# Sample states of a gated linear attention layer: their update moved from TensorE and VectorE to Pool

## The edit

Pool makes the new states. The 16 value rows go to a DRAM tensor `vd` and come back one row and two heads at a time, repeated over all 128 partitions (`vb`). The keys are transposed on TensorE and copied by ScalarE to `kT`, so that a key is a column of per-partition scalars. For each state Pool scales the old state by `aT` in place, scales `vb` by `kT` into `kv`, adds the two and issues the store. The outer products on TensorE, VectorE's `kms` and its updates are gone. The load of a later state is issued three states ahead, behind the store of the present one.

```diff
@@ -60,6 +60,7 @@
     x1d = nc.dram_tensor("x1d", [TOK + NS, 1024], F32, kind="Internal").ap()
+    vd = nc.dram_tensor("vd", [NS, 1024], BF16, kind="Internal").ap()
     ud = nc.dram_tensor("ud", [8, 128, 8, 256], BF16, kind="Internal").ap()
@@ -158,9 +159,11 @@
     oms = snr[:NS].rearrange("s a n -> s (a n)")
-    kms = [sb("kms%d" % i, [16, 512], BF16, esG) for i in range(2)]
+    vb = sb("vb", [128, 2, 256], BF16, esG)
+    kv = sb("kv", [128, 2, 256], F32, esG)
+    kT = sb("kT", [128, 4, 16], F32, esG)
     vS = sb("vS", [16, 1024], BF16, esG)
-    kS = sb("kS", [16, 512], BF16, esG)
+    kS = omTf[:NS, 512:1024]
     aT = sb("aT", [128, 4, 16], F32, esG)
@@ -273,9 +276,6 @@
             r5(("la", t + 1))
-        if t < 8:
-            r5(("pd", 4 * t))
-            r5(("pd", 4 * t + 1))
         if t == 0:
@@ -296,9 +296,6 @@
         r5(("g0", t))
-        if t < 8:
-            r5(("pd", 4 * t + 2))
-            r5(("pd", 4 * t + 3))
         if t == 9:
@@ -423,6 +420,9 @@
             sp_x(t)
+        for n in range(2):
+            sp.wait_ge(*is_read(("v%d" % n, 16)))
+        sp.dma_start(out=vd, in_=vS[:]).then_inc(S("vd_out"), 16)
         sp.wait_ge(*is_read(("us", 0)))
@@ -542,9 +542,42 @@
     def pool_s0(j):
         if j >= 4:
...
         pool.dma_start(out=s0b[j % 4], in_=D["sgla"][j // 2, 2 * (j % 2):2 * (j % 2) + 2].rearrange("h d v -> d h v")).then_inc(S("s0_dma%d" % (j % 4)), 16)
+    def pool_vb(j):
+        if j >= 1:
+            pool.wait_ge(S("pool_kv"), 2 * j)
+        s, hh = divmod(j, 2)
+        pool.dma_start(out=vb[:].rearrange("p h v -> p (h v)"), in_=vd[s:s + 1, 512 * hh:512 * (hh + 1)].broadcast_to([128, 512])).then_inc(S("vb_in"), 16)
+    def pool_state(j):
+        s, hh = divmod(j, 2)
+        if j == 0:
+            pool.wait_ge(*is_read(("pt", 16)))
+            pool.wait_ge(S("act_kT"), 1)
+        pool.wait_ge(S("s0_dma%d" % (j % 4)), 32 * (j // 4) + 16)
+        pool.wait_ge(S("act_s0f"), j + 1)
+        st = s0b[j % 4]
+        for i in range(2):
+            h = 2 * hh + i
+            pool.tensor_scalar(out=st[:, i, :], in0=st[:, i, :], scalar1=aT[:, h, s:s + 1], scalar2=None, op0=ALU.mult).then_inc(S("pool_decay"), 1)
+        pool.wait_ge(S("vb_in"), 16 * j + 16)
+        if j >= 1:
+            pool.wait_ge(S("pool_state"), j)
+        for i in range(2):
+            h = 2 * hh + i
+            pool.tensor_scalar(out=kv[:, i, :], in0=vb[:, i, :], scalar1=kT[:, h, s:s + 1], scalar2=None, op0=ALU.mult).then_inc(S("pool_kv"), 1)
+        if j < 31:
+            pool_vb(j + 1)
+        pool.wait_ge(S("pool_decay"), 2 * j + 2)
+        pool.wait_ge(S("pool_kv"), 2 * j + 2)
+        pool.tensor_tensor(out=st, in0=st, in1=kv[:], op=ALU.add).then_inc(S("pool_state"), 1)
+        pool.wait_ge(S("pool_state"), j + 1)
+        pool.dma_start(out=D["glas"][j // 2, 2 * (j % 2):2 * (j % 2) + 2].rearrange("h d v -> d h v"), in_=st).then_inc(S("s0_dma%d" % (j % 4)), 16)
@@ -568,11 +601,12 @@
             pool_s0(j)
+        pool.wait_ge(S("vd_out"), 16)
+        pool_vb(0)
         for j in range(32):
-            pool.wait_ge(*is_read(("pd", j)))
-            pool.dma_start(out=D["glas"][j // 2, 2 * (j % 2):2 * (j % 2) + 2].rearrange("h d v -> d h v"), in_=s0b[j % 4]).then_inc(S("s0_dma%d" % (j % 4)), 16)
-            if j < 28:
-                pool_s0(j + 4)
+            pool_state(j)
+            if 1 <= j < 29:
+                pool_s0(j + 3)
         pool.wait_ge(S("dve_oms"), 2)
@@ -812,12 +846,6 @@
         s, hh = divmod(j, 2)
-        pe.wait_ge(S("dve_kms"), s + 1)
-        pe.wait_ge(*is_free(("pd", j)))
-        for i in range(2):
-            h = 2 * hh + i
-            mm = pe.matmul(bk(("pd", j))[:, i * 256:(i + 1) * 256], kms[s % 2][:, h * 128:(h + 1) * 128], vS[:, h * 256:(h + 1) * 256], start=True, stop=True)
-        mm.then_inc(*fills(("pd", j)))
         pe.wait_ge(S("act_s0f"), j + 1)
@@ -851,7 +879,10 @@
         for h in range(4):
-            mm = pe.transpose(bkb(("pt2", 16))[:, h * 16:(h + 1) * 16], qS[:, h * 128:(h + 1) * 128], identb[:16, :16])
+            pe.transpose(bkb(("pt2", 16))[:, h * 16:(h + 1) * 16], qS[:, h * 128:(h + 1) * 128], identb[:16, :16])
+        pe.wait_ge(*is_read(("k", 16)))
+        for h in range(4):
+            mm = pe.transpose(bkb(("pt2", 16))[:, 64 + h * 16:64 + (h + 1) * 16], kS[:, h * 128:(h + 1) * 128], identb[:16, :16])
         mm.then_inc(*fills(("pt2", 16)))
@@ -1187,6 +1218,7 @@
         act.wait_ge(*is_full(("pt2", 16)))
+        act.copy(out=kT[:].rearrange("p h s -> p (h s)"), in_=bkb(("pt2", 16))[:, 64:128]).then_inc(S("act_kT"), 1)
         act.copy(out=qT[:].rearrange("p h s -> p (h s)"), in_=bkb(("pt2", 16))[:, 0:64]).then_inc(*reads_out(("pt2", 16)))
@@ -1497,22 +1529,6 @@
-    def dve_kms(s):
-
-        if s >= 2:
-            dve.wait_ge(*is_full(("pd", 2 * s - 3)))
-        dve.tensor_scalar(out=kms[s % 2][:], in0=kS[:], scalar1=identf[:NS, s:s + 1], scalar2=None, op0=ALU.mult).then_inc(S("dve_kms"), 1)
-
-    def dve_state(j):
-        s, hh = divmod(j, 2)
-        dve.wait_ge(*is_full(("pd", j)))
-        dve.wait_ge(S("act_s0f"), j + 1)
-        for i in range(2):
-            h = 2 * hh + i
-            ins = dve.scalar_tensor_tensor(out=s0b[j % 4][:, i, :], in0=s0b[j % 4][:, i, :], scalar=aT[:, h, s:s + 1],
-                                           in1=bk(("pd", j))[:, i * 256:(i + 1) * 256], op0=ALU.mult, op1=ALU.add)
-        ins.then_inc(*reads_out(("pd", j)))
-
     def dve_P2():
@@ -1534,9 +1550,6 @@
         dve.tensor_tensor(out=qaT[:], in0=qT[:], in1=aT[:], op=ALU.mult).then_inc(S("dve_qaT"), 1)
-        dve.wait_ge(*is_read(("k", 16)))
-        dve_kms(0)
-        dve_kms(1)
         dve_tqk(0)
@@ -1548,9 +1561,6 @@
                 dve_h1(t - 2)
-            if t < 8:
-                dve_state(4 * t)
-                dve_state(4 * t + 1)
             if t == 8:
@@ -1574,9 +1584,6 @@
                 dve_xn1(16)
-            if t < 8:
-                dve_state(4 * t + 2)
-                dve_state(4 * t + 3)
             if t in (10, 11):
@@ -1596,9 +1603,6 @@
             dve_out(t, 1)
-            if t < 7:
-                dve_kms(2 * t + 2)
-                dve_kms(2 * t + 3)
```

## The computation

```
S_t = diag(a_t) S_{t-1} + k_t^T v_t        # per sample row and head: 128 x 256, float32
o_t = q_t S_t
```

## Where the time went without the edit

| what | value |
|---|---|
| time, median of 3 runs | 1030.55 us (1029.67 to 1032.94) |
| the profiled execution's own time / span of its slowest core | 1030.73 us / 1029.5 us |
| busy over the span: PE, DVE, ACT, POOL | 930.0, 538.9, 468.0, 215.5 us |
| busy from 350 to 450 us (tiles with states): PE, DVE, ACT, POOL | 96.34, 57.18, 59.20, 23.22 us |
| the chain that ended last, by engine | PE 75%, ACT 10%, DVE 5%, issue 5%, DMA 3% |

### Its profile

The page is one execution under the profiler, slowest core; times in us unless marked ns, Lnnn a source line. Parts: engine busy times, 40 slices in busy tenths (PEclk is TensorE's granted clock), DMA queues, the critical chain, the costliest instruction groups (busy, mean ns, idle before and its releaser), DMA issues.

```text
span 1029.5 us, 17657 instructions; the slowest of 8 cores (1018.8 to 1029.5 us)
## 1 busy us (share of the span) xinstructions
PE 930.0 (90%) x5600; PEld 503.0 (49%) x5654; DVE 538.9 (52%) x972; ACT 468.0 (45%) x956; POOL 215.5 (21%) x182
## 2 busy tenths in 40 slices
PE   2889999999899999999999989989879698999995
PEld 1455555555444444545544445445556365554442
DVE  3577656556436555555444344434323733257778
ACT  4573222222346655565464454442333133567454
POOL 0000000000112222221000000007445243049283
PEclk9999999999899999999999999989999899999998
DMA  7536987600213344333111111334778587763345
GB/s 185 128 116 108 169 143 123 114 11 1 82 35 120 126 131 136 125 123 114 41 45 42 44 42 42 80 93 138 173 178 194 135 172 208 166 194 111 143 157 207
DMA packets 60822, 120.83 MB, mean 117 GB/s; under 512 B 6622, under 2 KB 40447, under 8 KB 58653
## 3 DMA queue, kind: packets, MB, share of 16 engines
q1 hardware_dynamic: 50717, 75.47, 24.1%
q0 software_dynamic: 10016, 44.23, 21.4%
HBM read 108.32 MB, written 40.63 MB: 145 GB/s over the span
## 4 chain that ended last, share of the span: by engine, by line
PE 75%; ACT 10%; DVE 5%; issue 5%; DMA 3%; SPq 0%; ACTq 0%; DVEq 0%
PE ps L675 21%; PE ps L717 14%; PE ps L933 9%; PE ps L786 6%; PE ps L796 6%; PE ps L970 6%; PE ps L993 4%; DMA ud<-sb_uc 2%; DMA sb_xr<-x 1%; ACT L1174 1%; PE ps L947 1%; ACT sb_xn L1172 1%; ACT sb_om L1137 1%; DVE sb_scct L1640 1%; DVE sb_ystage L1625 1%
## 5 line engine op out<-in xcount | busy, mean ns | idle before, releaser
L675 PE MATMUL ps<-sb_hT,sb_Wsc 128*128 128x416 bf16 (+1 forms) x1280 | 230.0, 343 | 4.7 <-DVE sb_hT L1349 4.6
L717 PE MATMUL ps<-sb_rr,sb_hT 128*128 128x512 bf16 (+1 forms) x789 | 184.8, 386 | 1.6 <-issue 0.2
L675 PEld LDWEIGHTS ps<-sb_hT,sb_Wsc 128*128 128x128 bf16 x1280 | 126.7, 99 | 106.7 <-issue 11.8
L717 PEld LDWEIGHTS ps<-sb_rr,sb_hT 128*128 128x128 bf16 (+1 forms) x816 | 79.4, 99 | 92.7 <-issue 10.4
L933 PE MATMUL ps<-sb_hT,sb_rr 128*128 128x416 bf16 (+1 forms) x640 | 115.2, 342 | 9.3 <-DVE sb_uc L1616 9.3
L933 PEld LDWEIGHTS ps<-sb_hT,sb_rr 128*128 128x128 bf16 x640 | 63.1, 99 | 59.2 <-issue 12.2
L624 POOL TENSOR_TENSOR sb_Wcv<-sb_eye,sb_wtap 128x1280 bf16<-128x1280 f32 x32 | 74.6, 2375 | 51.2 <-DMA sb_wtap<-wtap 39.5
L1172 ACT ACTIVATE sb_xn<-sb_xt 128x1024 bf16<-128x1024 f32 x16 | 16.9, 1057 | 131.0 <-PE ps L809 104.8
L1616 DVE SCALAR_TENSOR_TENSOR sb_uc<-ps,sb_smalls,sb_sg 128x416 bf16<-128x416 f32 (+1 forms) x40 | 37.8, 947 | 67.6 <-ACT sb_sg L1275 67.6
L1275 ACT ACTIVATE sb_sg<-ps,sb_smalls 128x416 f32<-128x416 f32 (+1 forms) x40 | 24.2, 604 | 95.1 <-PE ps L933 95.0
L786 PE MATMUL ps<-sb_Wob,sb_yT 128*128 128x512 bf16 (+1 forms) x270 | 65.7, 386 | 0.1
(11 more groups left out here) (228 smaller groups left out, 1380.7 us busy)
## 6 DMA issues: line engine op xcount, KB each, us to landing
sb_xr<-x SPq DMA_DIRECT2D x16, 512.0 KB, 5.2
sb_xt<-x SPq DMA_DIRECT2D x16, 512.0 KB, 3.7
sb_s0r<-sgla POOLq DMA_DIRECT2D x32, 256.0 KB, 3.3
glas<-sb_s0r POOLq DMA_DIRECT2D x32, 256.0 KB, 3.3
x1d<-sb_xt SPq DMA_DIRECT2D x16, 512.0 KB, 2.8
sb_rr<-x1d SPq DMA_DIRECT2D x16, 512.0 KB, 5.5
yd<-sb_ystage SPq DMA_DIRECT2D x64, 128.0 KB, 3.1
sb_ybl<-yd SPq DMA_DIRECT2D x32, 256.0 KB, 4.6
```

Of the source, the lines that this page charges most:

```text
L675: mm = pe.matmul(bk(key)[:, :n], Wsc[c % 3][:, g, kc, :], hT[:, kc, 416 * b:416 * b + n], start=(kc == 0), stop=(kc == 7))
L717: mm = pe.matmul(bk((nm, t))[:nt(t), :], hT[:, kc, col0(t):col0(t) + nt(t)], WG[nm][:, kc, :], start=(kc == 0), stop=(kc == 7))
```

## Measured

Change in run time: +6.8%.

The changed kernel takes 1100.23 us (median; 1098.9 to 1104.42) against 1030.11 us for the kernel before: a ratio of 1.068, 95% interval 1.065 to 1.072, so it is 7% slower. All times in this document are of executions in which neither die was disturbed; of four experiments only one or two executions were such, their times are given singly, and the lines shown for VectorE's update put back are of a core on the undisturbed die.

The account below looks back on a forecast made before the run. TensorE was taken to set the pace of the eight tiles with states, Pool staying just under it at about 5.6 us a state. Likeliest was 1030.5 - 10 = 1021 us, or about 1046 us if slower; no faster end was given.

Parts of the forecast that it names:

- the cost of a scaling: Pool, each state of the eight tiles: four scalings of 128x256, estimated without a trace row at 0.45 us each.
- TensorE's pace: Eight state tiles: new pitch about 23.2 us a tile or 5.8 us a state, which Pool had to stay under.
- The sum: Pool, once per state: adding two 128x512 tensors, put at about 1.35 us.
- the three issues: Pool, per state: issuing three transfers, two at 0.72 us and a smaller one estimated at 0.55 us.
- The 0.5 us allowed for semaphores and waits: Pool, per state: semaphores and the wait for the repeated v, raising 5.1 us to about 5.6 us.
- the gain of 10 us: TensorE, eight state tiles: removing outer products saves 32 times 0.30 us, about 10 us, all on the path.
- slower case: Pool, state tiles: scaling 0.68 us, v late, 6.6 us a state; 32 x 0.8 us less 10 gives about 1046 us.

## Looking back

### Why the prediction was wrong

**The main cause.** The changed kernel is slower by 70 us because Pool needs about 8.2 us for each of the 32 states, and the eight tiles that carry them gave a state 6.1 us: 32 x (8.2 - 6.1) is 67 us, and the tiles grew by 65.8 us. Pool is in front of everything there: a load of a later state is issued behind the update of the present one, ScalarE casts what was loaded, and TensorE's matrix-vector products wait for the cast, 59.1 us in all against under 2 before. That it is Pool's work, and not the transfers that ScalarE's wait names, was shown by changing the work alone: with the four scalings of a state made as two products of tensors, the same result and the same transfers, a state took 6.54 us and the kernel 1049 us, 51 us less. With the scaling of the old state left out it took 1052 us, 48 us less.

**The step that failed first: the cost of a scaling.** The forecast sized a state on Pool at 5.6 us, under the 5.8 it took for TensorE's pace, with four scalings of 128x256 at 0.45 us each, "by half the elements of the sum and one tensor read instead of two". They took 0.92 us each, 1.85 us more for a state. The sum (1.28 us against 1.35) and the three issues (2.07 against 1.99) were nearly right. The 0.5 us allowed for semaphores and waits were 1.1: twice a state Pool stands 0.55 us until its own result counts as complete, before it can issue the transfer that depends on it. 1.85 + 0.6 and small gaps make 5.6 into 8.2.

The guess that one input is cheaper than two was the error in it. Made as one instruction of 128x512, a scaling took 1.58 us, so it has about 0.27 us fixed and 2.6 ns per element; the sum of two tensors of that size took 1.28 us, and a product with the scalar repeated by the access pattern 1.05. Why a scaling is so dear stays open; it is not the type, for with bfloat16 in and out two of them took 1.83 us, as in float32. The Trainium skill, GPSIMD Engine Reference, § When to use GPSIMD, calls an operation of one input roughly line-rate on this engine; here a scaling by a scalar per partition took longer than the sum of two tensors, and the measurement decides. The Trainium skill's figure of about 2.6 cycles per element for the sum of two tensors (GPSIMD Engine Reference, § Performance versus the Vector engine) agrees with the trace: at the clock of 1.2 GHz that it gives for this engine that is an estimate of 2.2 ns per element, and the shortest of the sums of 128x1024 (2349 ns) and of the products of 128x512 (1262 ns) before the change differ by 2.1 ns per element.

**The second step that failed: the gain of 10 us.** The forecast took 32 x 0.30 us of outer products off the path because TensorE was busy some 96% there. With these products alone taken out of the kernel before, and nothing put on Pool, the time was 1032.2 against 1029.8 us, no gain, and the tile stayed at 24.4 us. TensorE then waited 5.1 us for casts and 5.5 us for the logarithm of the decay over seven tiles, which it had waited for 1.4 and 0 us before; all its standstills grew from 4.9 to 12.7 us, nearly the 8.4 us that the products had taken there. By these waits the next bound is ScalarE's chain in a tile, from TensorE's transposes of the normalized rows to the cast of the state, which is as long as TensorE's own work beside it; no run shortened that chain to prove it. A busy share of 96% said that the engine was full, not that the next bound was far.

**The way to the other side was named, but too small.** The forecast's slower case had 0.68 us for a scaling and a late v, 6.6 us a state, 1046 us. Its formula, states times the excess over the pace less the 10 us, comes near: for the 6.54 us a state of the kernel with products in place of scalings it gives 1044 us, and 1049 was measured; for 8.17 us it gives 1096, and 1100 was measured. It comes near although the gain of 10 us was not there, which is luck: 32 times the 0.3 us by which its pace of 5.8 us lies under the old 6.1 are the same 10 us, and the two errors cancel. What was wrong in the slower case was the size: a scaling cost 0.92 us and not 0.68, and the waits twice what was allowed.

**A bound that was passed over.** Behind Pool's work stands the single buffer of the repeated v: read, completed, issued again and landed, it takes 6.6 us a state by itself, more than the 6.1 of the kernel before. With VectorE's update put back, so that Pool had only the scaling of v, the kernel still took 1059.8 us; with three buffers for v as well it took 1038.1 and 1045.9, beside 1033.6 of the kernel before. So with one buffer even a fast Pool would not have made this change a gain. What holds that last kernel above 1030 us was not settled; its loads landed 5.8 us after their issue (median of the profiled core), 3.3 before the change, and TensorE waited 11.6 us for the casts.

**The lower clock did not set the pace.** The granted clock in the eight tiles fell from 0.99 to a mean of 0.86 of full speed, in tiles in which TensorE stood still for up to 8.9 us at a time: behind a standstill of 7.28 us it was at 0.50 (1.2 GHz), and 24 products took 7.72 us where 16 had taken 3.62. But Pool, whose interval of 8.17 us hardly varied through most of the stretch, was not waiting for TensorE, and from tile 8 on, with the waits gone, the clock was back at 1.00 and the tiles at their old length.

### What to carry to other kernels

Work moved to an idle engine has to be summed per step with every instruction, issue and completion of that engine, and held against the pace of the steps; an instruction form without a row in the trace is the term to measure by itself before the sum is trusted, for even the dearest row per element (1348 ns for 128x512) would have given 0.67 us where 0.92 was measured. The kernel before held a cheaper form: Pool's product of 128x1280 with both operands repeated by their access patterns took 2375 ns, 1.9 ns per element. If an engine is 96% busy, look at what it would wait for next before counting on what is taken from it: the short waits for other engines that are there already (0.47 us here) show how near the next bound is. And one buffer that is filled through DRAM for every step is a loop of its own, whose length is use, completion, issue and landing together.

### What the runs showed of the hardware that was not expected

On Pool a scaling by one scalar per partition is dearer than a product of two tensors: 1.58 us against 1.05 us for 128x512, when the second operand of the product is the same scalars repeated by the access pattern, and 1.28 us for the sum of two full tensors. In the changed kernel a dependent transfer issue on the same engine began 0.55 to 0.60 us after the end that the trace shows for the instruction before it in 55 of 62 cases, and 0.66 to 0.78 us in the others.
